# Hybrid encoder block on eight cores: opening order, gates of the merges four units ahead, bias tables behind the merge weights

## Chip, cores and metric

One Trainium2 chip, all 8 cores. Each core runs the same program on one of the 8 batch elements, and nothing passes between the cores. The metric is the device time in microseconds (us) of the slowest core.

## What is computed

One layer of an encoder on x (2048 tokens, 1024 channels, f32) per core, with matrix products in bf16:

```python
x = x + 0.5 * swiglu(rmsnorm(x, ffn1_norm), w_gate, w_up, w_down)     # D_FF = 2816
h = rmsnorm(x, mix_norm)
proj = h @ w_in
y_na, y_diff, y_mem = (attention of each branch) @ (w_br_na, w_br_diff, w_br_mem)
g = sigmoid(h @ w_gate + b_gate)                                      # 3 x 1024 columns
merged = g[0] * y_na + g[1] * y_diff + g[2] * y_mem
x = x + merged @ w_out
x = x + 0.5 * swiglu(rmsnorm(x, ffn2_norm), ...)
return rmsnorm(x, final_norm)
```

The branches are neighbourhood attention over a 32 x 64 grid of tokens (8 heads), differential attention (4 heads, two softmax maps) and cross-attention into 256 memory tokens.

## The kernel before

The program is written out by hand for each engine, as five instruction streams with semaphores between them. `pe` lists the stages in order: four transposed tiles of the first norm, the first FFN, the keys and values of the memory branch, the memory branch, merge 0, neighbourhood attention, merge 1, differential attention, merge 2, the output projection, the second FFN. `act`, `dve` and `pool` follow the same order. x stays in SBUF as `xs`, 16 tiles of 128 tokens; the normed and transposed h stays there as `hT`. Everything else shares one region that the traces call R. PSUM has eight banks; a trace calls banks 0, 1, 2 and 7 "B" and banks 3 to 6 "P".

**Queues.** TensorE (PE), ScalarE (ACT) and VectorE (DVE) each work through their own stream in order, so an instruction that waits holds up everything behind it on its engine. GpSimd (`pool`) only issues DMAs here: all weights, which are cast from f32 to bf16 on the way, and the bias tables `nab`. SyncE (`sp`) issues the loads of parameters, x and mem and the stores of y.

**The opening.** `sp` loads the parameters, then x tiles 0 to 3 one by one (semaphores xa0 to xa3, L1314), then three blocks of four tiles (x1 to x3, L1317), each once a pair of FFN weights has landed (L1316). `pool` issues the identity, then pairs 0, 1 and 2 of FFN weights (each 256 columns of gate at L326 and of up at L327, 1 MiB written together), then the first slab of down weights (L336). `act_norm_first` computes the four first tiles on ACT: a square with a sum (L239), the inverse root as Ln and Exp (L244, L246), and the scaled bf16 copy (L252), which PE transposes (L297) and DVE multiplies by the norm's gain into `hT` (L301).

**The first FFN.** It goes in units (cl, n): 128 hidden columns by 512 tokens. A unit is 8 matmuls of gate (L363), 8 of up (L372), a Silu on ACT (L404) and a product on DVE (L423). In the first group the units run through its six column groups for n = 0, then for n = 1 and so on; each pair of units needs one more pair of weights while n = 0, and the norm of the next four tiles is done beside them (`act_norm_beside`, which waits for x1, x2, x3).

**A merge** (`pe_merge`, `act_merge`, `dve_merge`, `pool_merge`) has 32 units: 8 column groups c by 4 token groups n. For unit i, PE computes the gate (8 matmuls, L656, bank 3 + i % 3), ACT its sigmoid (L684) into one of two buffers `sigs[b][i % 2]`, PE the branch output (4 matmuls, L665, bank i % 3), and DVE the product of the two (L692). In merges 1 and 2 DVE also adds it to `mergedT` (L695). These lines set the coupling, with b the merge's number:

```python
# gate(i), from unit 3 on: its bank must be free, so sigmoid i - 3 is done
ins._wait_ge(sm["g_sig"], 32 * b + i - 2)
# output(i), from unit 3 on: product i - 3 is done
ins._wait_ge(sm["g_y"], 32 * b + i - 2)
# act_merge, sigmoid i, from unit 2 on: product i - 2 is done (two buffers)
e.wait_ge(sm["g_y"], 32 * b + i - 1)
```

PE's order is gate 0, then for each i: gate i + 1, output i. The weights of column group c are loaded into one of two buffers (L646, L647) once the outputs of group c - 2 are done.

**What follows a merge.** After merge 0 the projections of neighbourhood attention start, after merge 1 `first_head` of differential attention (L931 to L940), for which DVE must clear its key buffers (L1147, L1148) after its last sum; after merge 2 the output projection (L1203). `load_na_bias(1)` (L727, the tables of head pair 1) is issued within merge 0, behind the weights of c = 3. They are needed in neighbourhood attention, from its ninth step on.

Of the kernel before, what the change touches and what calls it, by code (L numbers as in the profile page):

```python
# [8 lines left out]
AF = mybir.ActivationFunctionType  # L9
ALU = mybir.AluOpType  # L10
# [14 lines left out]
GIDX = [2, 0, 1]  # L25

SEMS = (
    ["xa0", "xa1", "xa2", "xa3", "x1", "x2", "x3", "par", "mwq", "ident", "mem", "wkv0", "wkv1", "nab", "wout", "gfin",
     "wsl0", "wsl1", "wm0", "wm1", "out0", "out1", "out2", "out3", "eps", "setup"]
    + [f"n{s}_{k}" for s in (1, 2, 3, 4) for k in ("ss", "ln", "rstd", "hb", "tr", "hT", "ob")]  # L30
    + [f"f{s}_{k}" for s in (1, 2) for k in ("w0", "w1", "w2", "wd0", "wd1", "gate", "up", "silu", "glu", "down", "x")]
    + [f"m_{k}" for k in ("ss", "ln", "rstd", "nb", "tr", "nT", "k", "mk", "vp", "mv", "one",
                          "qp", "q", "s", "exp", "pv", "rc", "on", "ot", "oT")]
# [64 lines left out]
def build_nc():  # L98
# [54 lines left out]
    def kpn(w2d):  # L153
        return w2d.rearrange("(k p) n -> p k n", p=128)
# [75 lines left out]
    with contextlib.ExitStack() as es:  # L230
# [18 lines left out]
        def scaled(e, s, t, nth):  # L249
            if t >= 2:  # L250
                e.wait_ge(sm[f"n{s}_tr"], t - 1)
            e.activation(out=hbs[t % 2], in_=xs[:, t, :], func=AF.Copy, scale=rstd[:, t:t + 1]  # L252
                         )._wait_ge(sm[f"n{s}_rstd"], nth).then_inc(sm[f"n{s}_hb"], 1)
# [11 lines left out]
        def act_norm_first(e):  # L265
            for t in range(4):
                e.wait_ge(sm[f"xa{t}"], 16)
                square(e, 1, t)
                if t:
                    scaled(e, 1, t - 1, t)  # L270
                inverse_root(e, 1, t, 1, t + 1)
            scaled(e, 1, 3, 4)

        def act_norm_beside(e, n, cl):

# [13 lines left out]
        def pe_norm_tile(e, s, t):  # L289
            if t >= 2:  # L290
                e.wait_ge(sm[f"n{s}_hT"], t - 1)
            elif s == 2:
                e.wait_ge(sm["m_nT"], 2)
            e.wait_ge(sm[f"n{s}_hb"], t + 1)
            for k in range(KD):
                c = slice(k * 128, (k + 1) * 128)
                ins = e.transpose(out=bkb(6 + t % 2)[:, c], in_=hbs[t % 2][:, c], identity=identb[:])  # L297
            ins.then_inc(sm[f"n{s}_tr"], 1)
# [19 lines left out]
        def pair_done(pi):  # L318

            return 18 + 2 * pi + 2 if pi < 3 else 8 * (pi + 1)  # L320

        def pool_ffn_pair(e, s, wg_d, wu_d, pi):
            sl = pi % 3
            if pi >= 3:
                e.wait_ge(sm[f"f{s}_up"], pair_done(pi - 3))
            e.dma_start(out=wgs[s][sl], in_=kpn(wg_d[:, pi * 256:(pi + 1) * 256])).then_inc(sm[f"f{s}_w{sl}"], 16)  # L326
            e.dma_start(out=wus[s][sl], in_=kpn(wu_d[:, pi * 256:(pi + 1) * 256])).then_inc(sm[f"f{s}_w{sl}"], 16)  # L327
# [12 lines left out]
        def pool_ffn(e, s, wg_d, wu_d, wd_d):  # L340
            for gi, grp in enumerate(GROUPS):
                for pi in grp:
                    pool_ffn_pair(e, s, wg_d, wu_d, pi)
                pool_ffn_down(e, s, wd_d, gi)

        def pe_ffn(e, s):
# [293 lines left out]
        def pool_merge(e, b, c):  # L640

            sl = c % 2
            if c >= 2:
                e.wait_ge(sm["g_yp"], 32 * b + 4 * (c - 1))
            g0 = GIDX[b] * 1024 + c * 128
            e.dma_start(out=wgts[sl], in_=kpn(wgate_d[:, g0:g0 + 128])).then_inc(sm[f"wm{sl}"], 16)  # L646
            e.dma_start(out=wbrs[sl], in_=kpn(wbr_d[b][:, c * 128:(c + 1) * 128])).then_inc(sm[f"wm{sl}"], 16)  # L647

        def pe_merge(e, b, branch_ready):

            def gate(i):
                c, n = i // 4, i % 4
                if n == 0:
                    e.wait_ge(sm[f"wm{c % 2}"], 32 * (4 * b + c // 2 + 1))
                for k in range(KD):
                    ins = e.matmul(bk(3 + i % 3), lhsT=wgts[c % 2][:, k, :], rhs=hT[:, k, n * 512:(n + 1) * 512],  # L656
                                   start=(k == 0), stop=(k == KD - 1))
                    if k == 0 and i >= 3:
                        ins._wait_ge(sm["g_sig"], 32 * b + i - 2)
                ins.then_inc(sm["g_gp"], 1)  # L660

            def output(i):
                c, n = i // 4, i % 4
                for k in range(4):
                    ins = e.matmul(bk(i % 3), lhsT=wbrs[c % 2][:, k, :], rhs=oT[:, k, n * 512:(n + 1) * 512],  # L665
                                   start=(k == 0), stop=(k == 3))
                    if k == 0 and i >= 3:
                        ins._wait_ge(sm["g_y"], 32 * b + i - 2)
                ins.then_inc(sm["g_yp"], 1)

            gate(0)
            for i in range(32):
                if i + 1 < 32:
                    gate(i + 1)
                if i == 0:
                    branch_ready()
                output(i)
# [556 lines left out]

        def act(e):
            e.wait_ge(sm["eps"], 1)
            act_norm_first(e)
            act_ffn(e, 1)
            for t in range(NT + 2):
                act_norm_tile(e, 2, t, lambda t: e.wait_ge(sm["f1_x"], 96 + 2 * t + 2))  # L1240
            act_memkv(e)
            act_mem(e)
            act_merge(e, 0)
            act_na(e)
            act_merge(e, 1)
            act_df(e)
            act_merge(e, 2)
            for t in range(NT):
                act_norm_tile(e, 3, t, lambda t: e.wait_ge(sm["wo_x"], 2 * t + 2))
            act_ffn(e, 2)  # L1250
            act_final(e)

        def dve(e):
            e.memset(epsb[:], EPS).then_inc(sm["eps"], 1)
            e.wait_ge(sm["par"], 16)
            for t in range(4):
                dve_norm_tile(e, 1, t, 0)
            dve_ffn(e, 1)
            for t in range(12, 16):
                dve_norm_tile(e, 2, t, 8)  # L1260
            dve_memkv(e)
            dve_mem(e)
            dve_merge(e, 0)
            dve_na(e)
            dve_df_con(e)
            dve_merge(e, 1)
            dve_df(e)
            dve_merge(e, 2)
            dve_out(e)
            dve_ffn(e, 2)  # L1270
            for t in range(13, 16):
                dve_final(e, t)

        def pool(e):
            e.dma_start(out=identb[:], in_=ident_d[:, :]).then_inc(sm["ident"], 16)
            pool_ffn(e, 1, w1g, w1u, w1d)
            pool_memkv(e)
            e.wait_ge(sm["m_vp"], 2)
            load_na_w(e, 0)
            load_na_bias(e, 0)  # L1280
            e.wait_ge(sm["m_s"], 8)
            for c in range(KD):
                pool_merge(e, 0, c)
                if c == 3:
                    load_na_bias(e, 1)
            for hp in range(1, 4):
                load_na_w(e, hp)
                if hp >= 2:
                    load_na_bias(e, hp)
            e.wait_ge(sm["a_s"], 48)  # L1290
            pool_merge(e, 1, 0)
            pool_merge(e, 1, 1)
            e.wait_ge(sm["a_job"], NAJ["p", 3, 11] + 1)
# [12 lines left out]
            e.dma_start(out=wout, in_=kpn(wout_d[:, :])).then_inc(sm["wout"], 16)
            for c in range(2, KD):
                pool_merge(e, 2, c)
            pool_ffn(e, 2, w2g, w2u, w2d)

        def sp(e):
            e.dma_start(out=par[:], in_=par_d[:, :]).then_inc(sm["par"], 16)
            for t in range(4):
                e.dma_start(out=xs[:, t, :], in_=x_d[128 * t:128 * t + 128, :]).then_inc(sm[f"xa{t}"], 16)  # L1314
            for i in range(1, 4):
                e.wait_ge(sm[f"f1_w{i - 1}"], 32)  # L1316
                e.dma_start(out=xs[:, 4 * i:4 * i + 4, :],  # L1317
                            in_=x_d[512 * i:512 * (i + 1), :].rearrange("(t p) d -> p t d", p=128)
                            ).then_inc(sm[f"x{i}"], 16)
            e.dma_start(out=memraw, in_=mem_d.rearrange("(t p) d -> p t d", p=128)).then_inc(sm["mem"], 16)  # L1320
            e.wait_ge(sm["wo_p"], 32)
            e.dma_start(out=gfin, in_=gfin_d[:, :]).then_inc(sm["gfin"], 16)
# [52 lines left out]
```

## Time and profile before

| | us |
|---|---|
| median of 2 runs (1901.26 and 1929.14) | 1915.2 |
| the profiled execution | 1905.47 |
| its span on the slowest core (core 5) | 1903.9 |
| spans of the eight cores | 1890.1 to 1903.9 |

The span runs from the first to the last instruction of the slowest core; 1.6 us of the execution lie around it. All times within the trace count from the start of the span. "Busy" is the time in which an engine's records run; a matmul's end is modelled, so back-to-back groups of 8 are listed with 1.89 us and start 1.73 us apart. "Clock" is the TensorE clock that was granted, as a share of 2.4 GHz.

### The profile page before, as it was taken

What the parts mean: (1) busy time and instruction counts of PE and PEld (TensorE: products, weight loads), DVE (VectorE), ACT (ScalarE), POOL (GpSimd) and SP (SyncE); (2) the same over time, 40 slices, a digit from 0 to 9 for tenths busy, and PEclk for the clock granted to TensorE, in tenths of its full rate; (3) what the DMA queues carried; (4) which work ended last, traced back from release to release, by engine and by line L of the source; (5) the groups of instructions that cost most, each with busy time, mean ns of one, the idle gap of its engine ahead of it and who ended that gap; (6) DMA issues with size and microseconds to landing.
All of it is one profiled execution on the core that took longest, in us unless ns stands there. A gap on an engine that the chain in (4) does not pass through costs nothing.

```text
span 1903.9 us, 29521 instructions; the slowest of 8 cores (1890.1 to 1903.9 us)
## 1 busy us (share of the span) xinstructions
PE 1797.7 (94%) x12096; PEld 945.0 (50%) x12096; DVE 827.6 (43%) x1415; ACT 724.4 (38%) x1036; POOL 129.2 (7%) x157
## 2 busy tenths in 40 slices
PE   4999999999999998889899999979999999999998
PEld 2444444444553466544576666654454444344443
DVE  1333332423742267765544445444563242424228
ACT  5520111022752346642277777772263101010115
POOL 1010000000001100112000000001100100000000
PEclk9999999999999999969899999999999999999999
DMA  9360414414066235715000100105802421333004
GB/s 212 92 77 12 51 29 44 56 23 45 5 59 55 25 29 48 68 15 54 7 10 11 18 2 1 18 2 70 91 1 45 50 40 23 56 45 56 1 0 177
DMA packets 148914, 81.88 MB, mean 43 GB/s; under 512 B 90224, under 2 KB 137616, under 8 KB 148784
## 3 DMA queue, kind: packets, MB, share of 16 engines
q0 software_dynamic: 143760, 61.42, 28.7%
q1 hardware_dynamic: 5024, 18.58, 2.8%
q8 instruction: 100, 1.64, 0.4%
q14 instruction: 30, 0.25, 0.0%
HBM read 133.00 MB, written 8.39 MB: 74 GB/s over the span
## 4 chain that ended last, share of the span: by engine, by line
PE 87%; DMA 4%; ACT 4%; DVE 3%; issue 1%; POOL 0%; DVEq 0%; ACTq 0%; POOLq 0%
PE P L391 16%; PE B L363 15%; PE P L656 8%; PE P L372 8%; PE B L372 7%; PE B L998 6%; PE P L979 4%; PE B L665 4%; PE B L742 3%; DMA R<-ffn_w_up 2%; ACT R L823 2%; PE B L748 2%; PE P L771 2%; PE B L544 1%; PE B L1203 1%; PE P L1203 1%
## 5 line engine op out<-in xcount | busy, mean ns | idle before, releaser
L404 ACT ACTIVATE R<-B 128x512 f32<-128x512 f32 x176 | 105.1, 597 | 696.5 <-PE B L363 696.4
L363 PE MATMUL B<-hT,R 128*128 128x512 bf16 x1408 | 337.6, 383 | 11.2 <-DMA R<-ffn_w_up 9.1
L391 PE MATMUL P<-R 128*128 128x512 bf16 x1408 | 313.0, 379 | 1.1 <-DVE xs L437 0.2
L1073 ACT ACTIVATE R<-P 128x1024 bf16<-128x1024 f32 x256 | 255.2, 1024 | 96.4 <-PE P L985 50.1
L363 PEld LDWEIGHTS B<-hT,R 128*128 128x128 bf16 x1408 | 137.9, 98 | 179.4 <-issue 18.7
L437 DVE SCALAR_TENSOR_TENSOR xs<-P,xs 128x512 f32<-128x512 f32 x256 | 176.9, 691 | 112.8 <-PE P L391 112.1
L391 PEld LDWEIGHTS P<-R 128*128 128x128 bf16 x1408 | 132.2, 97 | 175.4 <-issue 28.9
L656 PE MATMUL P<-hT,R 128*128 128x512 bf16 x768 | 186.6, 388 | 7.3 <-DMA R<-w_br_mem 4.6
L998 PE MATMUL B<-R 128*128 128x129 bf16 x2048 | 162.9, 220 | 10.4 <-DVE R L1118 8.3
L423 DVE TENSOR_TENSOR R<-B,R 128x512 bf16<-128x512 f32 x88 | 60.8, 691 | 252.8 <-PE B L372 238.2
L372 PE MATMUL B<-hT,R 128*128 128x512 bf16 x704 | 167.9, 382 | 0.0
L998 PEld LDWEIGHTS B<-R 128*128 128x128 bf16 x2048 | 133.2, 98 | 67.5 <-DVE R L1118 21.6
L372 PE MATMUL P<-hT,R 128*128 128x512 bf16 x704 | 166.3, 379 | 0.0
L423 DVE TENSOR_TENSOR R<-P,R 128x512 bf16<-128x512 f32 x88 | 60.8, 691 | 239.9 <-PE P L372 222.5
L684 ACT ACTIVATE R<-P,par 128x512 f32<-128x512 f32 x96 | 66.0, 687 | 197.2 <-PE P L656 197.2
L692 DVE TENSOR_TENSOR R<-B,R 128x512 f32<-128x512 f32 (+1 forms) x96 | 66.3, 691 | 148.7 <-PE B L665 148.7
L656 PEld LDWEIGHTS P<-hT,R 128*128 128x128 bf16 x768 | 76.2, 100 | 102.1 <-issue 14.1
L979 PE MATMUL P<-R 128*128 128x512 bf16 x384 | 114.1, 379 | 0.8 <-ACT R L1073 0.8
L372 PEld LDWEIGHTS B<-hT,R 128*128 128x128 bf16 x704 | 69.4, 99 | 85.2 <-issue 3.8
L372 PEld LDWEIGHTS P<-hT,R 128*128 128x128 bf16 x704 | 68.8, 98 | 82.3
L823 ACT ACTIVATE R<-P 128x640 bf16<-128x640 f32 (+1 forms) x128 | 79.7, 675 | 70.2 <-PE P L771 70.0
L665 PE MATMUL B<-R 128*128 128x512 bf16 x384 | 98.3, 380 | 0.0
(158 smaller groups left out, 1726.3 us busy)
## 6 DMA issues: line engine op xcount, KB each, us to landing
R<-ffn_w_gate POOLq DMA_DIRECT2D x22, 512.0 KB, 9.4
R<-ffn_w_up POOLq DMA_DIRECT2D x22, 512.0 KB, 11.8
R<-ffn_w_down POOLq DMA_DIRECT2D x6, 1536.0 KB, 18.9
y<-R SPq DMA_DIRECT2D x16, 512.0 KB, 2.6
R<-w_in POOLq DMA_DIRECT2D x28, 256.0 KB, 7.1
xs<-x SPq DMA_DIRECT2D x3, 2048.0 KB, 16.6
R<-w_gate POOLq DMA_DIRECT2D x24, 256.0 KB, 4.9
R<-nab POOLq DMA_DIRECT2D x4, 1344.0 KB, 17.4
```

Of the source, the lines that this page charges most:

```text
L363: ins = e.matmul(pg, lhsT=wgs[s][sl][:, k, cc * 128:(cc + 1) * 128], rhs=hT[:, k, n * 512:(n + 1) * 512], start=(k == 0), stop=(k == KD - 1))
L372: ins = e.matmul(pu, lhsT=wus[s][sl][:, k, cc * 128:(cc + 1) * 128], rhs=hT[:, k, n * 512:(n + 1) * 512], start=(k == 0), stop=(k == KD - 1))
L391: ins = e.matmul(bk(4 + d % 2), lhsT=actT[:, c, t * 128:(t + 1) * 128], rhs=wds[gi % 2][:, c, j * 512:(j + 1) * 512], start=(c == 0), stop ...
L404: e.activation(out=sgs[u % 2], in_=bk(u % 2), func=AF.Silu)._wait_ge(sm[f"f{s}_gate"], u + 1).then_inc(sm[f"f{s}_silu"], 1)
L423: e.tensor_tensor(out=actT[:, cl, n * 512:(n + 1) * 512], in0=bk(2 + u % 2), in1=sgs[u % 2], op=ALU.mult)._wait_ge(sm[f"f{s}_up"], u + 1). ...
L437: e.scalar_tensor_tensor(out=xt, in0=bk(4 + d % 2), scalar=0.5, in1=xt, op0=ALU.mult, op1=ALU.add)._wait_ge(sm[f"f{s}_down"], d + 1).then_ ...
L656: ins = e.matmul(bk(3 + i % 3), lhsT=wgts[c % 2][:, k, :], rhs=hT[:, k, n * 512:(n + 1) * 512], start=(k == 0), stop=(k == KD - 1))
L665: ins = e.matmul(bk(i % 3), lhsT=wbrs[c % 2][:, k, :], rhs=oT[:, k, n * 512:(n + 1) * 512], start=(k == 0), stop=(k == 3))
L823: e.activation(out=nE[i % 2][hh][:, 0:128 * w], in_=pairs[hh][:, 0:128 * w], func=AF.Exp).then_inc(sm["a_exp"], 1)
L979: ins = e.matmul(ps, lhsT=kk, rhs=ql if kt // 4 < n else qr, start=True, stop=True)
L998: ins = e.matmul(banks[a // 3][:, (a % 3) * 129:(a % 3) * 129 + 129], lhsT=dE[U % 3][:, m * 512 + j * 128:m * 512 + j * 128 + 128], rhs=dv ...
L1073: e.activation(out=dE[U % 3], in_=pairs[U % 2][:, :], func=AF.Exp, bias=-SLOPES[blk // 4] * 512.0 * abs(kt // 4 - blk % 4))._wait_ge(sm["d ...
```

## The change

There are four edits.

1. x blocks 1 to 3 are no longer issued by SyncE behind waits, but by GpSimd with no wait: x1 behind pair 1 of the FFN weights, x2 and x3 behind pair 2, ahead of the first slab of down weights. SyncE waits for x3 before it loads mem.
2. ACT runs a small Ln before its first wait for x, and of the four first tiles' norm keeps only the squares and inverse roots. The scaled copies move to DVE (`dve_norm_first`).
3. In the merges the gates run four units ahead of the outputs instead of one. Gate weights and branch weights get separate semaphores: gate weights of group c are issued once the gates of group c - 2 are done, branch weights still once its outputs are.
4. `load_na_bias(1)` goes behind all eight column groups of merge 0.

`act_merge` and `dve_merge`, their waits and buffers are unchanged.

```diff
             for t in range(4):
                 e.wait_ge(sm[f"xa{t}"], 16)
                 square(e, 1, t)
-                if t:
-                    scaled(e, 1, t - 1, t)
                 inverse_root(e, 1, t, 1, t + 1)
-            scaled(e, 1, 3, 4)
+
+        def dve_norm_first(e):
+
+            for t in range(5):
+                if t < 4:
+                    if t >= 2:
+                        e.wait_ge(sm["n1_tr"], t - 1)
+                    e.tensor_scalar(out=hbs[t % 2], in0=xs[:, t, :], scalar1=rstd[:, t:t + 1], scalar2=None, op0=ALU.mult
+                                    )._wait_ge(sm["n1_rstd"], t + 1).then_inc(sm["n1_hb0"], 1)
+                if t >= 1:
+                    if t == 1:
+                        e.wait_ge(sm["par"], 16)
+                    dve_norm_tile(e, 1, t - 1, 0)
...
                     pool_ffn_pair(e, s, wg_d, wu_d, pi)
+                    if s == 1 and gi == 0 and pi >= 1:
+                        load_x(e, pi)
+                if s == 1 and gi == 0:
+                    load_x(e, 3)
                 pool_ffn_down(e, s, wd_d, gi)
...
             if c >= 2:
+                e.wait_ge(sm["g_gp"], 32 * b + 4 * (c - 1))
+            g0 = GIDX[b] * 1024 + c * 128
+            e.dma_start(out=wgts[sl], in_=kpn(wgate_d[:, g0:g0 + 128])).then_inc(sm[f"wg{sl}"], 16)
+            if c >= 2:
                 e.wait_ge(sm["g_yp"], 32 * b + 4 * (c - 1))
-            g0 = GIDX[b] * 1024 + c * 128
-            e.dma_start(out=wgts[sl], in_=kpn(wgate_d[:, g0:g0 + 128])).then_inc(sm[f"wm{sl}"], 16)
             e.dma_start(out=wbrs[sl], in_=kpn(wbr_d[b][:, c * 128:(c + 1) * 128])).then_inc(sm[f"wm{sl}"], 16)
...
-            gate(0)
+            for i in range(4):
+                gate(i)
             for i in range(32):
-                if i + 1 < 32:
-                    gate(i + 1)
+                if i + 4 < 32:
+                    gate(i + 4)
                 if i == 0:
                     branch_ready()
                 output(i)
...
         def act(e):
             e.wait_ge(sm["eps"], 1)
+            e.activation(out=stat[:, 42:43], in_=epsb[:, 0:1], func=AF.Ln).then_inc(sm["table"], 1)
             act_norm_first(e)
...
                 pool_merge(e, 0, c)
-                if c == 3:
-                    load_na_bias(e, 1)
+            load_na_bias(e, 1)
...
-            for i in range(1, 4):
-                e.wait_ge(sm[f"f1_w{i - 1}"], 32)
-                e.dma_start(out=xs[:, 4 * i:4 * i + 4, :],
-                            in_=x_d[512 * i:512 * (i + 1), :].rearrange("(t p) d -> p t d", p=128)
-                            ).then_inc(sm[f"x{i}"], 16)
+            e.wait_ge(sm["x3"], 16)
             e.dma_start(out=memraw, in_=mem_d.rearrange("(t p) d -> p t d", p=128)).then_inc(sm["mem"], 16)
```

TensorE at the start of merge 0, before. L656 is the gate, L665 the branch output, and each row is one group of matmuls with what its first one waits for:

```order
L656 MATMUL P<-hT,R 128x512 [waits wm0]
L656 MATMUL P<-hT,R 128x512 x15
L665 MATMUL B<-R 128x512 [waits m_oT]
L665 MATMUL B<-R 128x512 x3
L656 MATMUL P<-hT,R 128x512 x8
L665 MATMUL B<-R 128x512 x4
L656 MATMUL P<-hT,R 128x512 [waits g_sig]
L656 MATMUL P<-hT,R 128x512 x7
L665 MATMUL B<-R 128x512 x4
```

The same place after the change, where L680 is the gate and L691 the output:

```order
L680 MATMUL P<-hT,R 128x512 [waits wg0]
L680 MATMUL P<-hT,R 128x512 x23
L680 MATMUL P<-hT,R 128x512 [waits g_sig]
L680 MATMUL P<-hT,R 128x512 x7
L680 MATMUL P<-hT,R 128x512 [waits wg1,g_sig]
L680 MATMUL P<-hT,R 128x512 x7
L691 MATMUL B<-R 128x512 [waits m_oT,wm0]
L691 MATMUL B<-R 128x512 x3
L680 MATMUL P<-hT,R 128x512 [waits g_sig]
L680 MATMUL P<-hT,R 128x512 x7
L691 MATMUL B<-R 128x512 x4
```

Before, two gates stood ahead of the first output; now there are five. From there on one gate and one output alternate in both, but the gate that stands between outputs i - 1 and i is that of unit i + 4 and no longer that of unit i + 1. Its wait for g_sig has the same form as before and so names a later sigmoid: number i + 1 instead of number i - 2.

GpSimd's queue in the opening, before:

```order
L1275 DMA identb<-ident 128x128
L326 DMA R<-ffn_w_gate 128x8x256
L327 DMA R<-ffn_w_up 128x8x256
L326 DMA R<-ffn_w_gate 128x8x256
L327 DMA R<-ffn_w_up 128x8x256
L326 DMA R<-ffn_w_gate 128x8x256
L327 DMA R<-ffn_w_up 128x8x256
L336 DMA R<-ffn_w_down 128x6x1024
```

After the change:

```order
L1301 DMA identb<-ident 128x128
L344 DMA R<-ffn_w_gate 128x8x256
L345 DMA R<-ffn_w_up 128x8x256
L344 DMA R<-ffn_w_gate 128x8x256
L345 DMA R<-ffn_w_up 128x8x256
L337 DMA xs<-x 128x4x1024
L344 DMA R<-ffn_w_gate 128x8x256
L345 DMA R<-ffn_w_up 128x8x256
L337 DMA xs<-x 128x4x1024 x2
L354 DMA R<-ffn_w_down 128x6x1024
```

One block of x now stands ahead of pair 2, and two stand behind it on the same queue.

## Rows read from the trace of the kernel before

**Rows 1.** The page: its first line, and the busy time of each engine.

```profile
span 1903.9 us, 29521 instructions; the slowest of 8 cores (1890.1 to 1903.9 us)
...
PE 1797.7 (94%) x12096; PEld 945.0 (50%) x12096; DVE 827.6 (43%) x1415; ACT 724.4 (38%) x1036; POOL 129.2 (7%) x157
```

**Rows 2.** Timeline of the opening: start, length, engine, line, operation, [idle before, releaser].

```profile
6.60 1.28 ACT L239 ACT_TABLE_LOAD   x1 [6.60 <-DMA xs<-x]
...
20.93 3.57 PE L363 MATMUL B<-hT,R 128*128 128x512 bf16 x8 [1.41 <-DVE hT L301]
...
32.79 3.52 PE L363 MATMUL B<-hT,R 128*128 128x512 bf16 x8 [2.36 <-DMA R<-ffn_w_up]
...
35.42 1.06 ACT L239 ACTIVATE R<-xs 128x1024 bf16<-128x1024 f32 x1 [6.08 <-DMA xs<-x]
...
48.23 3.57 PE L363 MATMUL B<-hT,R 128*128 128x512 bf16 x8 [6.74 <-DMA R<-ffn_w_up]
```

**Rows 3.** Chain that ended last, its longest piece: start, length, what.

```profile
6.59 41.40 DMA R<-ffn_w_up
```

**Rows 4.** Timeline, SyncE's queue: the three blocks of x.

```profile
19.73 28.69 SPq L1317 DMA_DIRECT2D xs<-x  x3
```

**Rows 5.** DMA view of 16-20, 60-64, 240-245 us: queue, packets, MB written, busy share.

```profile
q0 software_dynamic: 1248, 0.63, 131.0%
...
q1 hardware_dynamic: 306, 1.19, 90.7%
...
q0 software_dynamic: 433, 0.88, 106.5%
```

**Rows 6.** Timeline, one unit of merge 0 in its steady state.

```profile
574.91 1.89 PE L656 MATMUL P<-hT,R 128*128 128x512 bf16 x8
...
576.63 1.03 PE L665 MATMUL B<-R 128*128 128x512 bf16 x4
576.84 0.69 ACT L684 ACTIVATE R<-P,par 128x512 f32<-128x512 f32 x1 [1.90 <-PE P L656]
...
577.77 0.69 DVE L692 TENSOR_TENSOR R<-B,R 128x512 bf16<-128x512 f32 x1 [1.90 <-PE B L665]
```

**Rows 7.** Timeline, hand-overs: ACT to PE near 682 us, DVE to ACT near 1283 us.

```profile
681.65 1.08 ACT L823 ACTIVATE R<-P 128x512 bf16<-128x512 f32 x2 [15.75 <-PE P L771]
...
682.88 0.40 PE L771 MATMUL P<-R 64*128 64x128 bf16 x8 [1.33 <-ACT R L823]
...
1282.63 0.69 DVE L1131 TENSOR_REDUCE stat<-R 128x4 f32<-128x512 f32 x1
1283.35 0.30 ACT L1066 ACTIVATE stat<-stat,epsb 128x4 f32<-128x4 f32 x1 [6.81 <-DVE stat L1131]
```

**Rows 8.** Timeline, first and last records of the three merges, and what follows them.

```profile
570.59 3.62 PE L656 MATMUL P<-hT,R 128*128 128x512 bf16 x16
...
616.11 3.33 PE L656 MATMUL P<-hT,R 128*128 128x512 bf16 x8 [4.35 <-DMA R<-w_br_mem]
...
660.10 12.25 PE L742 MATMUL B<-hT,R 128*128 128x512 bf16 x56
...
833.33 6.05 PE L656 MATMUL P<-hT,R 128*128 128x512 bf16 x16
...
919.57 7.07 PE L935 MATMUL P<-hT,R 128*128 128x512 bf16 x32
...
921.03 0.69 DVE L695 TENSOR_TENSOR R<-R 128x512 bf16<-128x512 f32 x1
...
1285.24 5.38 PE L656 MATMUL P<-hT,R 128*128 128x512 bf16 x16
...
1372.01 3.62 PE L1203 MATMUL P<-R 128*128 128x512 bf16 x16
```

**Rows 9.** Windows of 2 us: length, PE busy (instructions), granted clock, DMA share, GB/s.

```profile
568.00:570.00 2.00, 0.84 (x12) 1.00 0.00 0
...
804.00:806.00 2.00, 0.94 (x16) 0.53 1.09 87
```

More of the change, by code:

```diff
@@ L28 @@
     ["xa0", "xa1", "xa2", "xa3", "x1", "x2", "x3", "par", "mwq", "ident", "mem", "wkv0", "wkv1", "nab", "wout", "gfin",
-     "wsl0", "wsl1", "wm0", "wm1", "out0", "out1", "out2", "out3", "eps", "setup"]
+     "wsl0", "wsl1", "wm0", "wm1", "wg0", "wg1", "out0", "out1", "out2", "out3", "eps", "setup"]
     + [f"n{s}_{k}" for s in (1, 2, 3, 4) for k in ("ss", "ln", "rstd", "hb", "tr", "hT", "ob")]
+    + ["n1_hb0", "table"]
     + [f"f{s}_{k}" for s in (1, 2) for k in ("w0", "w1", "w2", "wd0", "wd1", "gate", "up", "silu", "glu", "down", "x")]
@@ L293, in pe_norm_tile @@
                 e.wait_ge(sm["m_nT"], 2)
-            e.wait_ge(sm[f"n{s}_hb"], t + 1)
+            if s == 1 and t < 4:
+                e.wait_ge(sm["n1_hb0"], t + 1)
+            else:
+                e.wait_ge(sm[f"n{s}_hb"], t + 1 if s > 1 else t - 3)
             for k in range(KD):
@@ L320, in pair_done, with load_x @@
             return 18 + 2 * pi + 2 if pi < 3 else 8 * (pi + 1)
+        def load_x(e, i):
+            e.dma_start(out=xs[:, 4 * i:4 * i + 4, :],
+                        in_=x_d[512 * i:512 * (i + 1), :].rearrange("(t p) d -> p t d", p=128)).then_inc(sm[f"x{i}"], 16)
         def pool_ffn_pair(e, s, wg_d, wu_d, pi):
@@ L653, in gate @@
                 if n == 0:
-                    e.wait_ge(sm[f"wm{c % 2}"], 32 * (4 * b + c // 2 + 1))
+                    e.wait_ge(sm[f"wg{c % 2}"], 16 * (4 * b + c // 2 + 1))
                 for k in range(KD):
@@ L663, in output @@
                 c, n = i // 4, i % 4
+                if n == 0:
+                    e.wait_ge(sm[f"wm{c % 2}"], 16 * (4 * b + c // 2 + 1))
                 for k in range(4):
@@ L1254, in dve @@
             e.memset(epsb[:], EPS).then_inc(sm["eps"], 1)
-            e.wait_ge(sm["par"], 16)
-            for t in range(4):
-                dve_norm_tile(e, 1, t, 0)
+            dve_norm_first(e)
             dve_ffn(e, 1)
```

## Prediction

> **What bounds the kernel now.** I read the page first. TensorE (PE) is busy for 1797.7 of 1903.9 us [rows 1], so only 106 us of the span have no matmul, and whatever delays PE is paid in full. The chain of waits and the list of what PE waits for come next: the longest piece of the chain is a load of FFN weights that lands at 6.59 + 41.40 = 47.99 us [rows 3], and PE stands for it until 48.23 [rows 2]. Then I read the timeline of the opening and of the merges for what each edit touches. In a merge PE runs without a gap: gate at 574.91, output at 576.63, the next gate 0.86 us later. A unit is 1.72 + 0.86 = 2.59 us, all of it PE work, while ACT and DVE each idle 1.90 us before their 0.69 us [rows 6]. The engines beside PE have slack there only because the code lets PE run ahead of them.
>
> **The merges.** The sum is decided here. Now PE issues output i - 1, gate i + 4, output i. Gate i + 4 waits for sigmoid i + 1 (three banks). Sigmoid i + 1 waits for product i - 1 (two sigma buffers, unchanged). Product i - 1 waits for output i - 1, which stands directly ahead of the waiting gate. So no slack is left: from i = 1 to 27 each unit is one closed round through PE, DVE, ACT and back. Before, gate i + 1 needed sigmoid i - 2 and with it product i - 4, three outputs back.
>
> The round, step by step:
> - output issued to product started: 577.77 - 576.63 = 1.14 us [rows 6];
> - the product 0.69, the sigmoid 0.69 [rows 6];
> - DVE to ACT: 1283.35 - (1282.63 + 0.69) = 0.03 us [rows 7]. There the wait sits on the instruction; here it is one ahead of it, so I take 0.08;
> - ACT to PE: 682.88 - (681.65 + 1.08) = 0.15 [rows 7], taken as 0.14;
> - the gate's 8 matmuls until the output may start, 1.72 [rows 6].
>
> That is 4.46 us a unit against 2.59, with PE idle for 1.87 of it. Bounds for the hand-overs are 0.03 + 0.13 and 0.15 + 0.17, so 4.40 to 4.55.
>
> A merge thus takes 5 gates (8.65) + 27 x 4.46 (120.4) = 129.1 us until output 27 starts, and then outputs 27 to 31, 5 x 0.864 = 4.3: 133.4 us. Its PE work alone is 32 x 2.59 = 82.9.
> - Merge 0 lasts 660.10 - 570.59 = 89.5 us now [rows 8]. It includes the wait of 4.35 us for weights and the slow matmuls behind it (3.33 instead of 1.89 for eight), which vanish in the longer rounds. 133.4 - 89.5 = +43.9.
> - Merge 1 starts with slow matmuls, 6.05 us for sixteen instead of 3.45. These 2.6 us stay. What follows hangs on DVE, which must finish its sums and then clear key buffers. Its last sum ends at 921.72, 88.4 us after the start [rows 8]. After the last round DVE has four more products and sums of 1.42 us: the last ends 8.3 us after output 27 starts. 129.1 + 8.3 + 2.6 = 140.0, so +51.6.
> - Merge 2 takes 1372.01 - 1285.24 = 86.8 [rows 8]. The output projection waits for sigmoid 31, which waits for product 29 behind DVE's sums, 5.6 us after output 27; with 1.9 us of slow start, 136.6. +49.8.
>
> Sum of the merges: +145.3 us. Queued behind the waiting gate is output i, and for that DVE waits; nothing catches up, as the round is closed. The separate semaphores and the earlier gate weights are worth nothing: a group's load has four rounds (17.8 us) to land. The bias tables behind all weights cost nothing either: they are wanted in the ninth step of neighbourhood attention, tens of us after the merge.
>
> **The opening.** Pair 0 has landed when SyncE issues x1 at 19.73 [rows 4], and nothing until then changes but the norm. The early Ln takes the table load of 1.28 us [rows 2] out from between x0's arrival and its square, and the copies on DVE run beside ACT's squares, so hT is ready earlier by the 1.28 us at least. Pair 0 then binds, and the first gate starts near 19.8 instead of 20.93. Pair 1 now has the DMA engines to itself: alone, GpSimd's queue writes 0.63 MB in 4 us [rows 5], so 1.05 MB take 6.6 us and land at 26.3. PE needs them at 29.3, and its wait of 2.36 us until 32.79 is gone, with the slow matmuls behind it (3.52 us) [rows 2]. Next on the queue is x1, 2.1 MB. No row shows x on this queue. SyncE's queue moves 1.19 MB in 4 us nearly alone, 307 GB/s with the little beside it; GpSimd's wrote 0.88 MB in 5 us, 175 GB/s, where it read twice that [rows 5]. Bounds: 6.0 us if reading binds, 12 if writing does. I take 6.8 (SyncE's rate, the only one of this very transfer). Pair 2 lands at 26.3 + 6.8 + 6.6 = 39.7 (38.9 to 44.9), and PE starts its unit at 39.9 instead of 48.23: -8.3 us (-9.1 to -3.1). PE will have waited some 3.5 us, so this unit still starts slow, as it does now. ACT waits for x1 until 33.1 instead of 35.42 [rows 2] and so isn't late; x2 and x3 land at 47 and 53, and are wanted from 57 on.
>
> On that price the Trainium skill has a rule, "DMA: Bandwidth & Descriptors", section "Issuing engines are not separate DMA queues": every queue runs on the same 16 engines. By it the move from one queue to the other costs no bandwidth, which favours the short end; the rows here show 307 against 175 GB/s, written by different kinds of transfers, and leave it open.
>
> **The sum.** 1905.5 + 145.3 - 8.3 = 2042.5, say 2042 us. This is against the profiled execution's own time; the median of the two runs, 1915.2, lies 9.7 us above it and their lowest 4.2 below, which the range takes in.
>
> **Rivals.**
> 1. The clock doesn't hold in the rounds. In neighbourhood attention, with PE busy 0.94 of 2 us, it fell to 0.53 of full speed (804 to 806), yet from 568 to 570 it stayed at 1.00 with 0.84 [rows 9]. The rounds have 2.59 busy of 4.46, 58%, more than both. At 1.2 GHz a round is 3.43 (gate) + 1.95 + 0.69 + 0.69 + 0.22 = 6.98 us; throughout that would be 81 x 2.52 = +204 us, 2246. But there PE would be busy for 74% and should regain speed, so a mixture is likelier: a quarter of the rounds gives +51, 2093. The skill's page "TensorE: Matmul & The Clock Gate", section "A second HAM failure mode: psum-queue depth-cycling", says that small idle gaps between groups of matmuls make the clock swing; here it would be this rival.
> 2. The round isn't closed, because ACT's sigmoid gets ahead of what I read (as with three sigma buffers): then gates never wait, a merge takes its 82.9 us of PE work plus its slow start, and merge 0 saves the 6.6 us that it now takes beyond that. 1905.5 - 8.3 - 6.6 = 1891, not slower. It decides if sigmoid i + 1 is done within 0.86 us of the start of output i - 1, when PE turns to gate i + 4. The unchanged wait for product i - 1 speaks against it; so do the two buffers.
> 3. The opening gains nothing: x on GpSimd's queue at 12 us or more, descriptors that hold up pair 2, a later pair 1. The merges stay as above: 2047 to 2051.
>
> **How the numbers follow.** My forecast has 0.68, the clock rival 0.16, the opening that gains nothing 0.12, the open round 0.04. Predicted: 2042. The hand-overs give 81 x 0.1 = 8 us to either side, the opening +5, the spread between runs some 10: 2022 to 2060 for the likeliest alone. Towards the clock rival I go to its mixture, so the range is 2018 to 2092. A measurement of this kernel can tell about 2% (38 us) from no change. Slower by over 2%: 0.95, since all but the open round lie over 1944; within 2%: 0.04; faster: 0.01.
>
> **What would show it.** In the profile after, PE should wait for ACT's sigmoid (L711) in 26 or 27 units of each merge, 1.7 us each, 135 to 140 us in total, the costliest wait of PE; ACT should wait for DVE's product; a product should follow the last by 4.4 to 4.5 us. The merges should last 133 to 137 us. Merge waits for weights should be gone. In the opening, PE's wait near 30 us should be gone and that for pair 2 should end near 40. It would be wrong if gates in the merges don't wait, if the granted clock there is under 0.95, or if pair 2 lands after 45.

## The result, and the profile after

The changed kernel takes 2040.81 us (median of 11 runs) against 1907.18 us (median of 10 runs of the kernel before on the same chip): a ratio of 1.0693, 95% interval 1.0633 to 1.0753, so slower by 7%. The profiled execution took 2039.08 us. The forecast was 2042, with a range of 2018 to 2092. A few executions of either kernel, up to 2335 us, had a lower granted clock on the cores of a die; the ratios leave them out.

The page of the changed kernel: its first line, and the busy time of each engine.

```profile
span 2037.5 us, 29562 instructions; the slowest of 8 cores (2032.6 to 2037.5 us)
...
PE 1805.2 (89%) x12096; PEld 936.9 (46%) x12096; DVE 829.8 (41%) x1419; ACT 720.7 (35%) x1033; POOL 131.8 (6%) x160
```

The span grew by 133.6 us, PE's busy time by only 7.5 [rows 1]. So no work was added; PE stands still for longer. Where, the page's list of the costliest groups says (busy, mean ns of one | idle before, what ended it):

```profile
L680 PE MATMUL P<-hT,R 128*128 128x512 bf16 x768 | 184.9, 387 | 132.5 <-ACT R L711 132.5
...
L711 ACT ACTIVATE R<-P,par 128x512 f32<-128x512 f32 x96 | 66.0, 687 | 339.0 <-DVE R L719 322.3
L719 DVE TENSOR_TENSOR R<-B,R 128x512 f32<-128x512 f32 (+1 forms) x96 | 66.3, 691 | 289.1 <-PE B L691 289.1
```

The three lines close a circle. The gate (L680) waits for the sigmoid (L711), the sigmoid for the product (L719), the product for the branch output (L691), and the output stands on PE behind the gate. The list of what PE waits for has this as its first line (us in total, how often, the longest):

```profile
PE P L680 <- ACT R L711: 132.5, 81, 1.6
```

81 is 27 in each of three merges. The timeline of merge 0 shows the circle turning; it answers to [rows 6]. Columns: start, length, engine, line, operation, and in brackets the idle time before it and what ended that.

```profile
564.91 10.48 PE L680 MATMUL P<-hT,R 128*128 128x512 bf16 x40
...
575.24 1.03 PE L691 MATMUL B<-R 128*128 128x512 bf16 x4
...
577.89 1.90 PE L680 MATMUL P<-hT,R 128*128 128x512 bf16 x8 [1.63 <-ACT R L711]
...
579.63 1.03 PE L691 MATMUL B<-R 128*128 128x512 bf16 x4
580.77 0.69 DVE L719 TENSOR_TENSOR R<-B,R 128x512 bf16<-128x512 f32 x1 [3.71 <-PE B L691]
581.55 0.69 ACT L711 ACTIVATE R<-P,par 128x512 f32<-128x512 f32 x1 [3.71 <-DVE R L719]
...
582.29 1.90 PE L680 MATMUL P<-hT,R 128*128 128x512 bf16 x8 [1.64 <-ACT R L711]
...
694.03 4.48 PE L691 MATMUL B<-R 128*128 128x512 bf16 x20
...
698.35 13.98 PE L769 MATMUL B<-hT,R 128*128 128x512 bf16 x64
```

Product, sigmoid and gate each start 0.05 to 0.11 us after the end of what they wait for. From output at 579.63: 1.14 us to the product at 580.77, 0.69 for it, 0.09 to the sigmoid at 581.55, 0.69 for that, 0.05 to the gate at 582.29, and 1.74 until the next output. That is a round of 4.40 us, against 2.59 before; PE, DVE and ACT each run once in it and idle for the rest. Five outputs without gates between them end the merge (694.03), and it has lasted 698.35 - 564.91 = 133.4 us.

The ends of merges 1 and 2, which answer to [rows 8]:

```profile
870.32 9.91 PE L680 MATMUL P<-hT,R 128*128 128x512 bf16 x40
880.07 1.03 PE L691 MATMUL B<-R 128*128 128x512 bf16 x4
...
1004.27 7.07 PE L962 MATMUL P<-hT,R 128*128 128x512 bf16 x32 [0.93 <-ACT R L711]
...
1006.03 0.69 DVE L722 TENSOR_TENSOR R<-R 128x512 bf16<-128x512 f32 x1
...
1370.69 10.60 PE L680 MATMUL P<-hT,R 128*128 128x512 bf16 x40
...
1505.43 3.61 PE L1230 MATMUL P<-R 128*128 128x512 bf16 x16 [1.03 <-ACT R L711]
```

The opening of the changed kernel, in the same columns; it answers to [rows 2].

```profile
21.11 3.57 PE L385 MATMUL B<-hT,R 128*128 128x512 bf16 x8 [2.83 <-DMA R<-ffn_w_up]
...
35.84 1.06 ACT L240 ACTIVATE R<-xs 128x1024 bf16<-128x1024 f32 x1 [6.33 <-DMA xs<-x]
...
43.48 3.38 PE L385 MATMUL B<-hT,R 128*128 128x512 bf16 x8 [5.97 <-DMA R<-ffn_w_up]
```

The first gate now waits for weights instead of for `hT`. The wait of 2.36 us near 30 is gone. The wait for pair 2 ends at 43.48 instead of 48.23. Between the cores these times vary by some us; as a mean over the eight, pair 2's wait ended at 48.80 before and at 42.66 after, and merge 0 began at 570.94 and 564.66. The new opening is thus worth 6.3 us as a mean, and they last until the merge.

The times add up. Between the slowest cores of the two executions merge 0 begins 5.7 us earlier, and the merges are longer by 43.9, 48.0 (to DVE's last sum, 1006.72 - 870.32 = 136.4 instead of 88.4) and 47.9 (134.7 instead of 86.8), 139.8 together. 139.8 - 5.7 = +134.1, against +133.6 in the span. Merge 0 of the changed kernel took 133.4 us on this core and 131.5 to 131.8 on the other seven, where its first gates were not slow.

### The profile page after: what moved, and what is told of

It is laid out like the page before. It is cut to its first block, busy times and chain, and to the rows that moved or that the text cites. A ratio compares the mean times of both kernels' runs of the same rounds, so it can differ in the third digit from the quotient of the medians.

```text
span 2037.5 us, 29562 instructions; the slowest of 8 cores (2032.6 to 2037.5 us)
## 1 busy us (share of the span) xinstructions
PE 1805.2 (89%) x12096; PEld 936.9 (46%) x12096; DVE 829.8 (41%) x1419; ACT 720.7 (35%) x1033; POOL 131.8 (6%) x160
## 3 DMA queue, kind: packets, MB, share of 16 engines
q8 instruction: 100, 1.64, 0.3%
## 4 chain that ended last, share of the span: by engine, by line
PE 83%; ACT 6%; DVE 6%; issue 2%; DMA 2%; POOL 0%; DVEq 0%; ACTq 0%; POOLq 0%
PE P L413 15%; PE B L385 14%; PE P L680 9%; PE P L394 7%; PE B L394 7%; PE B L1025 5%; PE B L691 4%; PE P L1006 4%; DVE R L719 3%; PE B L769 3%; ACT R L711 3%; DMA R<-ffn_w_up 2%; ACT R L850 2%; PE B L775 1%; PE P L798 1%
## 5 line engine op out<-in xcount | busy, mean ns | idle before, releaser
L680 PE MATMUL P<-hT,R 128*128 128x512 bf16 x768 | 184.9, 387 | 132.5 <-ACT R L711 132.5
L711 ACT ACTIVATE R<-P,par 128x512 f32<-128x512 f32 x96 | 66.0, 687 | 339.0 <-DVE R L719 322.3
L719 DVE TENSOR_TENSOR R<-B,R 128x512 f32<-128x512 f32 (+1 forms) x96 | 66.3, 691 | 289.1 <-PE B L691 289.1
L680 PEld LDWEIGHTS P<-hT,R 128*128 128x128 bf16 x768 | 69.7, 99 | 246.5 <-ACT R L711 172.3
L394 PEld LDWEIGHTS P<-hT,R 128*128 128x128 bf16 x704 | 68.7, 98 | 82.4
L691 PE MATMUL B<-R 128*128 128x512 bf16 x384 | 96.6, 379 | 0.0
```

Source lines behind the costliest of these rows:

```text
L394: ins = e.matmul(pu, lhsT=wus[s][sl][:, k, cc * 128:(cc + 1) * 128], rhs=hT[:, k, n * 512:(n + 1) * 512], start=(k == 0), stop=(k == KD - 1))
L711: e.activation(out=sigs[b][i % 2], in_=bk(3 + i % 3), func=AF.Sigmoid, bias=par[:, bcol:bcol + 1])._wait_ge(sm["g_gp"], 32 * b + i + 1).th ...
L719: e.tensor_tensor(out=tts[b][i % 2] if b else mslice, in0=bk(i % 3), in1=sigs[b][i % 2], op=ALU.mult)._wait_ge(sm["g_sig"], 32 * b + i + 1 ...
```

## The experiments

Theory A is the forecast's: at a distance of four each unit is a closed round, because the sigmoid of unit i + 1 needs one of two sigma buffers, and so product i - 1. The other letters are its rivals, and for the opening and the bias tables theories of their own; what each stands for and expects is in the quotes. `gates1`, `gates3`, `sigma3` and `opening` ran on one chip (median of the kernel before 1907.73 us), the other four on another (1908.52). All are built on the changed kernel.

**Distance one, all else as changed (`gates1`).**

```diff
-            for i in range(4):
+            for i in range(1):
                 gate(i)
             for i in range(32):
-                if i + 4 < 32:
-                    gate(i + 4)
+                if i + 1 < 32:
+                    gate(i + 1)
```

> The changed kernel with its gates one unit ahead again; the opening, the split semaphores of the merge weights and the bias tables behind all weights stay. Theory A (the loss is the closed round output - product - sigmoid - gate that four units of distance make with two sigma buffers): no wait of a gate for a sigmoid, a unit takes 2.59 us, the three merges last 83 to 86 us each; the kernel is at before less the opening's 5.7 us, less 6.6 us in merge 0 and some 2.8 in the others: 1890 us, ratio 0.990 to 0.995 to before. Theory B (the split semaphores or the earlier gate weights themselves delay the units): units stay at 4.4 us and the time near 2040.

Measured: 1892.41 us, 0.9915 of before (0.9894 to 0.9936). All of the loss is gone, and a little is gained. The page's line for the gate has no idle time left at all:

```profile
L680 PE MATMUL P<-hT,R 128*128 128x512 bf16 x768 | 184.4, 384 | 0.0
```

The timeline of its merge 0, first record, one unit, and the first record behind the merge:

```profile
567.70 3.62 PE L680 MATMUL P<-hT,R 128*128 128x512 bf16 x16
...
602.24 1.03 PE L691 MATMUL B<-R 128*128 128x512 bf16 x4
602.44 0.69 ACT L711 ACTIVATE R<-P,par 128x512 f32<-128x512 f32 x1 [1.90 <-PE P L680]
...
603.10 1.89 PE L680 MATMUL P<-hT,R 128*128 128x512 bf16 x8
...
604.83 1.03 PE L691 MATMUL B<-R 128*128 128x512 bf16 x4
...
650.58 4.70 PE L769 MATMUL B<-hT,R 128*128 128x512 bf16 x21
```

A unit takes 2.59 us, the merge 650.58 - 567.70 = 82.9: its PE work and nothing else. The sigmoid waits for PE here, not for DVE. The loss is thus in none of the other edits: opening, semaphores and bias tables are all still as in the changed kernel.

**Distance three (`gates3`), and two (`gates2`).** The same edit, with 3 or 2 in place of 1.

```diff
-            for i in range(4):
+            for i in range(3):
                 gate(i)
             for i in range(32):
-                if i + 4 < 32:
-                    gate(i + 4)
+                if i + 3 < 32:
+                    gate(i + 3)
```

> The changed kernel with the gates three units ahead instead of four, nothing else. Theory A: gate i + 3 waits for sigmoid i and with it for product i - 2, whose output was issued 3.44 us earlier (0.86 + 1.72 + 0.86), while product and sigmoid are done 2.66 us after that output's start. So no gate waits, units take 2.59 us, and the whole loss is gone in one step: about 1892 us, ratio 0.99. Theory C (every unit of distance costs something, for instance by PSUM banks held longer): a loss between, 1930 to 2000 us.

Measured: 1898.75 us, 0.9947 (0.993 to 0.9964). The one step from three to four takes the ratio from 0.9947 to 1.0693. The timeline of its merge 0 shows why three is still free:

```profile
600.54 1.03 PE L691 MATMUL B<-R 128*128 128x512 bf16 x4
...
601.41 1.89 PE L680 MATMUL P<-hT,R 128*128 128x512 bf16 x8
601.68 0.69 DVE L719 TENSOR_TENSOR R<-B,R 128x512 bf16<-128x512 f32 x1 [1.90 <-PE B L691]
...
602.46 0.69 ACT L711 ACTIVATE R<-P,par 128x512 f32<-128x512 f32 x1 [1.90 <-DVE R L719]
...
603.13 1.03 PE L691 MATMUL B<-R 128*128 128x512 bf16 x4
...
604.00 1.89 PE L680 MATMUL P<-hT,R 128*128 128x512 bf16 x8
```

The sigmoid here already waits for the product, as at distance four. But the gate that needs it starts at 604.00, 3.46 us behind output 600.54, since another gate and another output (3.45 us of PE work) stand between. The way through DVE and ACT takes 602.46 + 0.69 - 600.54 = 2.61 us, plus 0.05. It leaves 0.8 us of slack. At distance four only one output, 0.86 us, stands between, and 2.66 - 0.86 = 1.8 us are missing; with the ends of matmuls as modelled, PE's idle time reads 1.64.

Distance three isn't quite as fast as one. On the slowest core one weight wait is left, in merge 1. The timeline of GpSimd's queue and of PE around it:

```profile
860.42 0.75 POOL L671 DMA_DIRECT2D R<-w_br_na  x1 [7.74 <-PE B L691]
861.17 2.65 POOL L931 DMA_DIRECT2D R<-w_in  x3
863.78 0.91 POOL L668 DMA_DIRECT2D R<-w_gate  x1
...
877.48 3.17 PE L680 MATMUL P<-hT,R 128*128 128x512 bf16 x8 [4.75 <-DMA R<-w_gate]
```

The queue stood 7.74 us for outputs, to load branch weights, and then issued three loads of `w_in`, and only then the gate weights, at 863.78. They landed 13.6 us later, at 877.4. `gates1` at the same place:

```profile
856.29 0.75 POOL L671 DMA_DIRECT2D R<-w_br_na  x1 [2.56 <-PE B L691]
857.04 2.64 POOL L931 DMA_DIRECT2D R<-w_in  x3
863.09 0.88 POOL L668 DMA_DIRECT2D R<-w_gate  x1 [3.41 <-PE P L680]
```

There the gate weights go out hardly earlier, and PE wants them only 0.9 us later, at 873.60 against 877.48 - 4.75 = 872.73. But they landed in 6.7 us instead of 13.6: `w_in` had gone out 6 us ahead of them, and not directly ahead. With four gates in front of the first output, all outputs come later; they hold the branch weights back, and with them `w_in`, until the gate weights' own turn. So the separate semaphores don't free the gate weights of what the branch weights wait for: both loads are in one queue. The matmuls behind this wait are slow, too, and merge 1 lasts 91.8 us on this core, against 84.6 on the slowest of `gates1`. Six of the eight cores of `gates3` have this wait, of 0.3 to 4.8 us.

> The changed kernel with gates two units ahead. Gate i + 2 waits for sigmoid i - 1 and so for product i - 3: slack of two units, so no gate waits for ACT; merges of 83 to 86 us, between gates1 (0.9915) and gates3 (0.9947), which differed by a wait of 4.75 us for gate weights in merge 1. Whether that wait is there with two units tells if it comes from the distance (gates need their weights earlier, while GpSimd issues the weights of differential attention and its constants first): I expect 0 to 2.5 us of it and a ratio of 0.992 to 0.994.

Measured: 1892.34 us, 0.9922 (0.9905 to 0.9938), which is `gates1` again. The wait for gate weights is nearly gone (0.4 and 0.2 us on two cores, none on six). There is no cost per unit of distance either: one and two are equal, and three adds the weight wait of merge 1.

**A third sigma buffer, distance four kept (`sigma3`).**

```diff
-    sigs = [[rv(off + i * 2048, 2048, F32) for i in range(2)] for off in (55296, 55296, 71680)]
+    sigs = [[rv(o, 2048, F32) for o in offs] for offs in ((55296, 57344, 63488), (55296, 57344, 63488), (71680, 73728, 81920))]
...
-            if i >= 2:
-                e.wait_ge(sm["g_y"], 32 * b + i - 1)
+            if i >= 3:
+                e.wait_ge(sm["g_y"], 32 * b + i - 2)
...
-                out=sigs[b][i % 2]
+                out=sigs[b][i % 3]
...
-                in1=sigs[b][i % 2]
+                in1=sigs[b][i % 3]
```

> The changed kernel with four units of distance kept and a third sigma buffer, so that sigmoid i waits for product i - 3. Theory A: the round opens by one unit, gates don't wait, 2.59 us a unit, about 1892 us, ratio 0.99. Theory D (the three PSUM banks of the gates are what four units of distance overrun): the buffers change nothing, 4.4 us a unit, about 2040 us, ratio 1.07.

Measured: 1899.6 us, 0.9958 (0.9942 to 0.9973). PE's order is that of the slow kernel, and the 7% are gone with 2 KiB per partition more. Gates four ahead aren't bad in themselves; they are bad with two buffers behind them. The time is still some 8 us above the 1892 expected. What this kernel's list of waits has left for the gate is weights again: the same wait in merge 1, 4.2 to 7.4 us on all eight cores, with one of up to 1.4 us ahead of it on four. Merge 1 lasts 92.3 us as a mean over the cores, against 84.3 in `gates1`. The slowest core's line:

```profile
PE P L680 <- DMA R<-w_gate: 7.0, 1, 7.0
```

**The new opening alone (`opening`).** Merges and bias tables are again those of the kernel before, with one semaphore for both weights of a column group; all ahead of them is as changed. Of the semaphores' part of the edit the diff shows the wait ahead of the gate weights.

```diff
             if c >= 2:
-                e.wait_ge(sm["g_gp"], 32 * b + 4 * (c - 1))
+                e.wait_ge(sm["g_yp"], 32 * b + 4 * (c - 1))
...
-            for i in range(4):
-                gate(i)
+            gate(0)
             for i in range(32):
-                if i + 4 < 32:
-                    gate(i + 4)
+                if i + 1 < 32:
+                    gate(i + 1)
...
                 pool_merge(e, 0, c)
-            load_na_bias(e, 1)
+                if c == 3:
+                    load_na_bias(e, 1)
```

> The kernel before with the opening of the change alone: x behind the first weights on GpSimd's queue, early Ln, scaled copies on DVE. The merges, their weights and the bias tables are as before. My reading of the two profiles: 5 to 6 us faster than before (1900 us, ratio 0.995 to 0.998), with pair 2 landing near 43 us instead of 48 and the wait near 30 us gone. Rival: the 5.7 us by which merge 0 starts earlier in the changed kernel are a difference between the two profiled cores and the opening is worth 0 to 2 us (ratio 0.999 to 1.001).

Measured: 1900.78 us, 0.9956 (0.9941 to 0.9972). That is 7 us by the medians and 8 by the ratio, 5 at the least; the expected 5 to 6 lie at the edge of it. So nothing of the opening's gain is taken back in the 1850 us behind it. The wait for weights in merge 0 is still there, 4.23 us on its slowest core.

**Which part of the opening (`xqueue`, `normonly`).** Both have the gates one unit ahead. `xqueue` puts the scaled copies back on ACT and drops the early Ln, and x stays on GpSimd's queue:

```diff
                 square(e, 1, t)
+                if t:
+                    scaled(e, 1, t - 1, t)
                 inverse_root(e, 1, t, 1, t + 1)
...
+            scaled(e, 1, 3, 4)
...
-            e.activation(out=stat[:, 42:43], in_=epsb[:, 0:1], func=AF.Ln).then_inc(sm["table"], 1)
             act_norm_first(e)
```

> The kernel gates1 (0.9915 of before) with the first four tiles' norm as before (scaled copies on ACT, no early Ln) and x still on GpSimd's queue. Theory E (the opening's 6 us come from the order of the loads alone): pair 0 and pair 2 land as in the changed kernel, the first gate starts 0.5 to 1 us later, pair 2's wait still ends near 43 us, and the time is that of gates1 within 0.1%: 0.991 to 0.993. Theory F (the norm's 0.8 us at the first gate reach the end): 0.8 us more, which this can't tell from E by time, only by where pair 2's wait ends.

Measured: 1892.66 us, 0.9924 (0.9907 to 0.994), the same as `gates1` and as `gates2` on its own chip. `normonly` is the other half: the changed norm, but x1 to x3 issued by SyncE behind its old waits.

```diff
-                    if s == 1 and gi == 0 and pi >= 1:
-                        load_x(e, pi)
-                if s == 1 and gi == 0:
-                    load_x(e, 3)
...
-            e.wait_ge(sm["x3"], 16)
+            for i in range(1, 4):
+                e.wait_ge(sm[f"f1_w{i - 1}"], 32)
+                load_x(e, i)
```

> The kernel gates1 with x back on SyncE's queue behind its waits and the norm of the first tiles as changed (early Ln, copies on DVE). Theory E: the first gate starts 0.5 to 1 us earlier than before, but the waits for pairs 1 and 2 end at 33 to 35 and 47 to 51 us as before; the opening's 6 us are gone, ratio about 0.9945. Theory F: part of them stays, 0.992.

Measured: 1900.08 us, 0.9958 (0.9945 to 0.9971), 7.4 us above `xqueue`, which ran on the same chip. In PE's timeline of `normonly` the waits of the old opening are back:

```profile
37.77 3.57 PE L381 MATMUL B<-hT,R 128*128 128x512 bf16 x8 [7.20 <-DMA R<-ffn_w_up]
...
53.95 1.44 PE L381 MATMUL B<-hT,R 128*128 128x512 bf16 x3 [6.51 <-DMA R<-ffn_w_up]
```

Theory E is borne out: the gain is the order of the loads. The norm's part starts the first gate 0.8 us earlier (as a mean over the cores at 20.75 us in `gates1`, at 21.53 in `xqueue`). PE then waits for pair 2 in nearly every case, and merge 0 begins at 565.5 us in `gates1`, 565.9 in `gates2` and 565.7 in `xqueue`, as means. So nothing of the 0.8 us is seen at the merge; in the time it would be too small to tell.

**The bias tables back at c = 3 (`biasback`),** with the gates one unit ahead.

```diff
             for c in range(KD):
                 pool_merge(e, 0, c)
-            load_na_bias(e, 1)
+                if c == 3:
+                    load_na_bias(e, 1)
```

> The kernel gates1 with the bias tables of head pair 1 again behind the weights of c = 3. Theory G (the wait of 4.35 us in merge 0 is the tables' 1.3 MB ahead of the next weights on one queue, and the split semaphores don't help): a wait of 4 to 5 us in merge 0 returns, with slow matmuls behind it, +6 us on gates1, ratio 0.994 to 0.995. Theory H (gate weights issued once the gates of c - 2 are done come early enough to hide the tables): at most 1.5 us of wait, ratio 0.991 to 0.9925.

Measured: 1895.14 us, 0.9939 (0.9918 to 0.9959), 2.8 us above `gates2` on the same chip; the intervals overlap, so the size is not settled. In the traces a wait for weights of 0.8 to 4.1 us is back in merge 0 on seven of eight cores, which `gates1` has on none. Its slowest core:

```profile
610.39 2.41 PE L680 MATMUL P<-hT,R 128*128 128x512 bf16 x8 [4.07 <-DMA R<-w_gate]
612.60 1.91 PE L691 MATMUL B<-R 128*128 128x512 bf16 x4
```

The result lies between what G and H expected. That the tables bring back a wait in merge 0 is shown; that their move is worth about 3 us is likely.

This kernel differs from `opening` in the merge weights' semaphores alone, so the two tell what these are worth. As means over the cores, merge 0 lasts 89.2 us in `opening`, 85.1 here and 83.1 in `gates1`, and the wait in it is 4.0, 1.9 and 0 us. The separate semaphores, with the gate weights issued earlier, thus take off 4.1 us there and the tables' move 2.0. For merges 1 and 2 together the three kernels take 171.8, 169.3 and 169.0 us. The times agree (1900.78, 1895.14, 1892.41 us), though `opening` and `biasback` ran on different chips. Theory G's half that the semaphores don't help is wrong.

## Why the prediction came out as it did

**The closed round held, and was the whole of the loss.** Distance 1, 2 and 3 remove it, and so does a third buffer with the distance left at four. Theory A stands and its rivals B, C and D fall. The round was put at 4.46 us and is 4.40: 0.05 instead of 0.14 from ACT to PE, 1.74 instead of 1.72 for the gate. DVE to ACT took 0.09, and 0.08 was taken. "26 or 27 units of each merge" is 27, and the 132.5 us of wait lie just under the 135 to 140.

**The sum of the merges was mis-sized, +145.3 for +139.8 us.** Merge 0 came out at 133.4 us as forecast, but by two misses that cancel: 27 rounds were 1.6 us shorter, and the first five gates longer (10.33 us until the first output instead of 8.65), since merge 0 starts slow too on this core, at a granted clock of 0.61 from 564.9 to 567 us, which was not counted there. On the other seven cores it was 131.5 to 131.8 us. For merge 1, 140.0 was forecast and 136.4 measured. Of that, 1.6 are the rounds. 1.5 are the slow start: "These 2.6 us stay" was wrong, since 880.07 - 870.32 = 9.75 is only 1.1 above the 8.65 of full speed. The last 0.5 or so are DVE's tail (1006.72 - 998.87 = 7.85 instead of 8.3). Merge 2 took 134.7 instead of 136.6; 1.6 of that are the rounds again.

**The opening was mis-sized, -8.3 for -6.3 us.** Its order of events held: pair 2 still bound, and it landed within the range of 38.9 to 44.9. What failed is the sum 26.3 + 6.8 + 6.6 = 39.7, in which each load on the queue starts when the one ahead has landed and a pair's "1.05 MB take 6.6 us". From landing to landing pair 1 took 8.0 us, x1 6.9 and pair 2 7.6, and pair 0 landed only at 20.8 instead of ahead of 19.8. The DMA view, for the issues at 3.14, 4.86, 5.73 and 7.35 us (count, KB, us to landing), gives these landings:

```profile
R<-ffn_w_up POOLq DMA_DIRECT2D x1, 512.0 KB, 17.7
...
R<-ffn_w_up POOLq DMA_DIRECT2D x1, 512.0 KB, 23.9
...
xs<-x POOLq DMA_DIRECT2D x1, 2048.0 KB, 30.0
...
R<-ffn_w_up POOLq DMA_DIRECT2D x1, 512.0 KB, 35.9
```

3.14 + 17.7 = 20.8, 4.86 + 23.9 = 28.8, 5.73 + 30.0 = 35.7 and 7.35 + 35.9 = 43.3 us. With x1, ACT's wait for it ended later than forecast too, at 35.84 us instead of 33.1. From 28 to 32 us, when nearly all that moved was x1 (290 of 332 packets were of 2 KB or more), the queue's share was this:

```profile
q0 software_dynamic: 332, 1.21, 100.0%
```

1.21 MB in 4 us is 303 GB/s, close to the 1.19 MB that SyncE's queue wrote in as long [rows 5], 298 GB/s, or 307 with the little beside it. So of the two prices the transfer kept its own, whatever queue issued it. By the Trainium skill, "DMA: Bandwidth & Descriptors", section "Issuing engines are not separate DMA queues", all queues run on the same 16 engines; this trace agrees, with 303 against 298 GB/s.

The rate of a pair was right as well: from 21 to 25 us the queue wrote 0.62 MB, as in the row that the price came from. But the loads overlap. From 33 to 36 us, where x1 had not landed yet, 819 of 847 packets were under 2 KB, as all 1222 were from 16 to 20 us when only weights moved: pair 2 was on its way. From 25 to 28 us x1 moved beside the end of pair 1 in the same way. Between the landings of pair 0 and pair 2 the queue wrote 5.12 MB, while pair 1, x1 and pair 2 are 4.2 MB. A load's landing thus comes later than its own bytes ask for, since later loads already take their share. That x1 took 6.9 us for the 6.8 chosen is in part luck, as it began before pair 1 had landed and pair 2 before x1 had.

**The two misses have opposite signs.** The merges were put 5.5 us too high, and the opening's gain on the slowest core 2.6 us too high (8.3 for 5.7). So the sum forecast, +137.0 us, lies only 3.4 above the measured +133.6, nearer than the merges alone; 0.5 of it lies in other stages.

**"Worth nothing" was right for this kernel, and not in general.** Behind closed rounds of 4.40 us, weights have time to land, so neither the place of the bias tables nor the gate weights' semaphore could show. Take the rounds away, and both matter: `biasback` brings a wait in merge 0 back, `opening` has twice as much of it, and distance three or the third buffer meets a new one in merge 1. With the gates one ahead, the semaphores and the tables' place together give 8 us more than the opening alone (`gates1` against `opening`, on one chip), some 3 of them by the tables and the rest by the semaphores.

**The rival of the clock did not come.** It had 0.16. The windows within the three merges of the changed kernel: length, busy time of PE, PEld, DVE, ACT and POOL (instructions), granted clock, DMA share, GB/s.

```profile
575.00:690.00 115.00, 72.47 (x316) 28.71 (x315) 17.97 (x26) 17.86 (x26) 11.06 (x13) 1.00 0.31 28
885.00:990.00 105.00, 65.74 (x287) 25.93 (x285) 33.22 (x48) 16.49 (x24) 16.11 (x23) 1.00 0.32 29
1385.00:1495.00 110.00, 69.08 (x302) 27.29 (x300) 34.61 (x50) 17.18 (x25) 14.19 (x17) 1.00 0.31 32
```

PE is busy for 63% and idles 1.64 us in every round, and yet the clock stays at 1.00, its level of 2.4 GHz, for all of a hundred us. The Trainium skill's page "TensorE: Matmul & The Clock Gate", section "A second HAM failure mode: psum-queue depth-cycling", warns of clocks that swing with small idle gaps. With these gaps nothing of it was seen here. The open round (0.04) fell by the 81 waits, and the opening that gains nothing (0.12) by -6.3.

**A version that beats both** is the changed kernel with the gates one or two units ahead: 1892.4 us, 0.8% under the kernel before and 7.3% under the changed one.

## What to carry to other kernels

Before you let an engine run further ahead, follow the chain once around: the instruction that runs ahead, the buffer that its consumer fills, who empties that buffer, and what he in turn waits for. The distance that is free is set by all the buffers on that way together. Three banks and two sigma buffers allowed three units, and three and three allowed four. By the waits in the code a fourth bank would do the same as the third sigma buffer, but that was not run. One step beyond the free distance the loop closes, and from three to four units the loss is a step of 1.8 us a unit and no slope. By the same waits a distance of five would make gate i + 5 wait for product i, whose output stands behind it on PE, and the kernel would never end; that was not run either. In the order of the program the sign is an instruction that waits for something which hangs on the one directly ahead of it in its own stream. And an edit that "costs nothing" beside a stall has to be weighed again once that stall is gone.

## What was not expected of the hardware

- The clock fell behind a single long gap, and not behind many short ones. In `biasback` PE was nearly idle from 606.5 to 610.4 us; in the windows behind that, with PE busy throughout, the clock was granted at 0.80 and 0.50 before it came back, so that the four matmuls of an output took 1.91 us instead of 1.03. The rounds' gaps of 1.64 us in every 4.40 left it at 1.00. Why it was 0.53 in neighbourhood attention [rows 9] stays open. Windows of `biasback`, in the columns above:

```profile
606.50:610.40 3.90, 0.01 (x1) 0.04 (x2) 0.62 (x1) 0.00 (x0) 0.39 (x1) 1.00 1.20 112
610.40:612.40 2.00, 2.00 (x8) 0.88 (x9) 0.00 (x0) 0.00 (x0) 0.00 (x0) 0.80 0.26 26
612.40:614.40 2.00, 2.00 (x6) 0.70 (x5) 0.00 (x0) 0.69 (x1) 0.00 (x0) 0.50 0.00 0
```

- On one queue x moved, f32 to f32, at 303 GB/s (28 to 32 us), and weights cast from f32 to bf16 at 155 GB/s written (21 to 25 us). The next load starts to move before the last has landed, so that a pair of 1.05 MB came 7.6 to 8.0 us behind the landing ahead of it, where 155 GB/s alone would give 6.8.
